# RWKV-7 chunks: two heads on the two halves of the partitions, and D taken as the transpose of Dt

**Profile.** How to read it: one execution, slowest core, us unless ns; L and a number is a source line. 1 busy time by engine, 2 the same in 40 slices (tenths; PEclk the granted TensorE clock), 3 DMA queues, 4 the chain that set the end, 5 groups by cost and what they waited for, 6 DMA issues and landing times. The chain is left out here.

```text
span 3813.6 us, 56873 instructions
## 1 busy us (share of the span) xinstructions
PE 3457.8 (91%) x21905; PEld 2909.4 (76%) x21906; DVE 1685.5 (44%) x3936; ACT 718.2 (19%) x1508; POOL 342.8 (9%) x467
## 2 busy tenths in 40 slices
PE   7959999988989979889894999999999999999996
PEld 4547777745856848758542999999999999999985
DVE  3416576515344353353366444444444444443321
ACT  2213343312122221121121111111111111110100
POOL 0000000000101102001112000000011111001100
PEclk9975577688778777787796999999999999999998
DMA  2020000010000000000242899999989998888751
GB/s 105 0 56 1 1 1 1 1 32 16 1 17 1 1 17 1 1 17 1 97 174 88 268 301 300 300 297 297 299 279 301 296 298 265 280 288 252 235 162 27
DMA packets 389553, 512.42 MB, mean 134 GB/s; under 512 B 20616, under 2 KB 300840, under 8 KB 389416
## 3 DMA queue, kind: packets, MB, share of 16 engines
q1 hardware_dynamic: 369128, 441.24, 35.2%
q0 software_dynamic: 18848, 64.53, 6.5%
q10 hardware_dynamic: 1440, 4.74, 0.3%
HBM read 472.42 MB, written 38.04 MB: 134 GB/s over the span
## 5 line engine op out<-in xcount | busy, mean ns | idle before, releaser
L517 PE MATMUL x_PU<-x_hT,w 128*128 128x128 f32 (+5 forms) x8192 | 1018.4, 288 | 38.4 <-issue 38.4
L517 PEld LDWEIGHTS x_PU<-x_hT,w 128*128 128x128 f32 x8192 | 1004.8, 193 | 53.1 <-issue 46.0
L550 PE MATMUL x_PY<-x_act_T,x_w 128*128 128x128 f32 (+5 forms) x4096 | 519.4, 285 | 0.0
L550 PEld LDWEIGHTS x_PY<-x_act_T,x_w 128*128 128x128 f32 x4096 | 502.8, 191 | 3.1
L658 DVE TENSOR_SCALAR x_glu<-x_PU,x_bias 128x256 f32<-128x256 f32 x256 | 123.8, 484 | 529.9 <-PE x_PU L517 529.9
L630 ACT ACTIVATE x_sig<-x_glu 128x256 f32<-128x256 f32 x256 | 106.7, 417 | 1326.7 <-DVE x_glu L658 1326.7
L675 DVE TENSOR_SCALAR x_yT<-x_PY,x_bias 128x256 f32<-128x256 f32 x256 | 112.1, 479 | 382.1 <-PE x_PY L550 382.1
L731 POOL DMA_INDIRECT out_rows<-x_ysb,x_idx_out x54 | 86.7, 1605 | 1412.8 <-DVE x_ysb L687 1283.0
L1652 PE MATMUL f_PX<-xnT,f_W 128*128 128x512 f32 x384 | 175.7, 619 | 17.6 <-DMA f_W<-in_w_in 17.6
L1652 PEld LDWEIGHTS f_PX<-xnT,f_W 128*128 128x128 f32 x384 | 75.7, 198 | 119.1 <-issue 96.0
L921 PE MATMUL p_PP<-w_nsa,xnT 128*128 128x512 f32 (+1 forms) x384 | 141.7, 529 | 3.0 <-ACT gates L962 1.5
(11 more groups left out here) (896 smaller groups left out, 4757.4 us busy)
## 6 DMA issues: line engine op xcount, KB each, us to landing
w<-in_moe_w SPq DMA_DIRECT2D x256, 1024.0 KB, 7.7
x_w<-in_moe_w SPq DMA_DIRECT2D x64, 2048.0 KB, 7.7
f_W<-in_w_in SPq DMA_DIRECT2D x12, 512.0 KB
w_nsa<-in_w_in SPq DMA_DIRECT2D x8, 652.0 KB, 13.4
yT<-in_x SPq DMA_DIRECT2D x8, 512.0 KB, 6.4
c_W<-in_nsa_cmp_w SPq DMA_DIRECT2D x2, 2048.0 KB
wout<-in_w_out SPq DMA_DIRECT2D x8, 512.0 KB, 13.8
x<-in_x ACTq DMA_DIRECT2D x8, 512.0 KB
```

The costliest lines, as they stand in the source:

```text
L517: last = nc.tensor.matmul(PU[:, c % 4, side, 0:N], w1[c // 2][:, k, side, (c % 2) * P:(c % 2 + 1) * P], hT[:, k, 0:N], start=(k == 0), sto ...
L550: last = nc.tensor.matmul(PY[:, pair % 2, c % 2, 0:N], w2[c // 4][:, k, (c % 4) * P:(c % 4 + 1) * P], act_T[:, k, 0:N], start=(k == 0), st ...
```

**Starting point.**

| what | value |
|---|---|
| median of 3 runs | 3837.24 us (3775.1 to 3846.66) |
| profiled execution, its own time | 3815.45 us |
| span of the profiled execution | 3813.6 us, mean granted clock 0.862 |
| PE busy | 3457.8 us (91%) |
| PEld busy | 2909.4 us (76%) |
| DVE busy | 1685.5 us (44%) |
| ACT busy | 718.2 us (19%) |
| POOL busy | 342.8 us (9%) |

**Reference program.**

```python
def step(state, inp):
    r_t, w_t, k_t, v_t, av_t, bv_t = inp
    sa = jnp.einsum('bhij,bhj->bhi', state, av_t)
    state = state * w_t[:, :, None, :] + sa[..., :, None] * bv_t[..., None, :] + v_t[..., :, None] * k_t[..., None, :]
    y_t = jnp.einsum('bhij,bhj->bhi', state, r_t)
    return state, y_t
xs = tuple(jnp.swapaxes(t, 0, 1) for t in (rh, decay, kh, vh, a_vec, b_vec))
_, y = lax.scan(step, jnp.zeros((B, H, N, N), f32), xs)
```

**Change tried.** Three things change together in the chunks phase. `D` of the next level is no longer updated by a product and an addition; `Dt` is updated first, transposed on TensorE, and copied to `D` by ScalarE, so a level has three parts instead of two. The two heads of a pair lie on partitions 0 to 63 and 64 to 127 of the maps, the state and `qt`, instead of side by side on partitions 0 to 63. The products with an identity that added `ar` to `qt` and the decay `dc` to the map `g` are gone: VectorE adds `ar` to `qt`, and forms `HD = ST * last + H` ahead of each state step. `LV` lies beside `A` in `tk`, so W and Z of a head come from one product of 128 columns.

```diff
@@ features_phase
-            link(nc.vector.tensor_tensor(F["dc"][:, :, :], R["ident2"][:, None, :].broadcast_to([P, NCH, CH]), last_c, ALU.mult))
+            nc.vector.tensor_copy(F["last"][:, :], cum[:, :, CH])
@@ chunks_phase
-        K_LV, K_W, K_MAPS, K_STATE, K_OUT = range(3 + 2 * LEVELS, 8 + 2 * LEVELS)
+        K_LV, K_W, K_MAPS, K_STATE, K_OUT = range(2 + 3 * LEVELS, 7 + 3 * LEVELS)
+        (BE, KE, V, A, LV) = range(5)
+        maps = lambda B, c: B["DD"][:, 2 * P:3 * P] if c else B["S"][1][:, 0:P]
+        out = lambda B, hh: B["S"][1][:, 2 * P:2 * P + CH] if hh else B["DD"][:, 0:CH]
@@ TensorE, step
-                    last = nc.tensor.matmul(B["S"][1][0:CH, hh * CH:(hh + 1) * CH],
-                                            F["gh"][:, t, c, 2 * hh * CH:(2 * hh + 1) * CH], ST[:, 2 * t + c, hh, :],
-                                            start=True, stop=True)
+                    last = nc.tensor.matmul(B["S"][0][rows(hh), P + c * CH:P + (c + 1) * CH], F["g"][rows(hh), t, c, :],
+                                            ST[rows(hh), 2 * t + c, :], start=True, stop=True)
@@ TensorE, k == 0
-                    if n:
-                        pe.wait_ge(q["q_out"], 3 * n)
@@ TensorE, levels
+                    elif part == 2:
+                        pe.wait_ge(q["dt_ready"], LEVELS * n + l + 1)
+                        for hh in range(2):
+                            last = nc.tensor.transpose(B["X"][:, (2 + hh) * P:(3 + hh) * P], Dt[:, hh, :], T["ident"][:, :])
+                        last.then_inc(q["d_done"], 1)
                     else:
                         pe.wait_ge(q["p_out"], LEVELS * n + l + 1)
-                        if l:
-                            pe.wait_ge(q["dt_ready"], LEVELS * n + l)
-                        if l < LEVELS - 1:
-
-                            for hh in range(2):
-                                last = nc.tensor.matmul(B["X"][:, (2 + hh) * P:(3 + hh) * P], Dt[:, hh, :], B["Ps"][:, hh, :],
-                                                        start=True, stop=True)
-                            last.then_inc(q["d_done"], 1)
                         for hh in range(2):
                             last = nc.tensor.matmul(B["DD"][:, hh * P:(hh + 1) * P], B["Ps"][:, hh, :], Dt[:, hh, :],
                                                     start=True, stop=True)
@@ TensorE, K_W
-                        nc.tensor.matmul(B["S"][1][:, 2 * hh * CH:(2 * hh + 1) * CH], Dt[:, hh, :], tk[:, 0, rows(hh)],
-                                         start=True, stop=True)
-                        last = nc.tensor.matmul(B["S"][1][:, (2 * hh + 1) * CH:(2 * hh + 2) * CH], Dt[:, hh, :],
-                                                B["LV"][:, hh, :], start=True, stop=True)
+                        last = nc.tensor.matmul(B["S"][1][:, hh * P:(hh + 1) * P], Dt[:, hh, :],
+                                                tk[:, hh, A:LV + 1, :], start=True, stop=True)
@@ TensorE, K_MAPS
-                        o = B["S"][0][0:CH, hh * P:(hh + 1) * P]
-                        nc.tensor.matmul(o, WZ[:, hh, 0, :], sc[:, hh, 1, :], start=True, stop=False)
-                        last = nc.tensor.matmul(o, T["ident"][:, rows(hh)], F["ar"][:, 1, tok], start=False, stop=True)
+                        last = nc.tensor.matmul(B["S"][0][rows(hh), 0:P], WZ[:, hh, 0, :], sc[:, hh, 1, :], start=True, stop=True)
...
-                            nc.tensor.matmul(g, WZ[half, hh, 0, :], tk[half, 1, rows(hh)], start=True, stop=False)
-                            nc.tensor.matmul(g, T["ident"][:, rows(hh)], F["dc"][:, 2 * t + c, :], start=False, stop=True)
+                            nc.tensor.matmul(maps(B, c)[rows(hh), 0:CH], WZ[half, hh, 0, :], tk[half, hh, BE, :],
+                                             start=True, stop=True)
@@ ScalarE
+                elif 3 <= k < K_LV and (k - 3) % 3 == 2:
+                    l = (k - 3) // 3
+                    act.wait_ge(q["d_done"], (LEVELS - 1) * n + l + 1)
+                    nc.scalar.activation(B["D"][:, :, :], quad(B["X"][:, 2 * P:4 * P]), ACT.Copy).then_inc(q["d_back"], 1)
...
-                    act.wait_ge(q["q_done"], 3 * n + 1)
-                    nc.scalar.activation(F["qt"][:, t, :, :], quad(B["S"][0][0:CH, 0:2 * P]), ACT.Copy).then_inc(q["q_out"], 1)
@@ VectorE, add
+                dve.wait_ge(q["g_out"], 2 * (t // 2) + c + 1)
+                dve.wait_ge(chain["state_added"], at + 1)
+                nc.vector.scalar_tensor_tensor(out=B["HD"][:, :], in0=ST[:, at, :], scalar=F["last"][:, at:at + 1],
+                                               in1=maps(B, c)[:, CH:2 * CH], op0=ALU.mult, op1=ALU.add
+                                               ).then_inc(q["h_added"], 1)
+                dve.wait_ge(q["h_added"], 2 * (t // 2) + c + 1)
                 dve.wait_ge(chain["state_done"], at + 1)
@@ VectorE, levels
-                    if l < LEVELS - 1:
-                        dve.wait_ge(q["d_done"], (LEVELS - 1) * n + l + 1)
-                        nc.vector.tensor_tensor(D[:, :, :], quad(B["X"][:, 2 * P:4 * P]), D[:, :, :], ALU.add
-                                                ).then_inc(q["d_ready"], 1)
@@ VectorE, K_MAPS
+                    dve.wait_ge(q["q_done"], 3 * n + 1)
+                    nc.vector.tensor_tensor(F["qt"][:, t, :], B["S"][0][:, 0:P], F["ar"][:, 1, t * P:(t + 1) * P], ALU.add
+                                            ).then_inc(q["q_out"], 1)
```

More of the change, by code:

```diff
@@ L1580, in _ @@
             rest(1)
-            dve.wait_ge(q["l_rest"], 16 * 9)
+            dve.wait_ge(q["l_rest"], 16 * 8)
             nc.vector.tensor_scalar(R["omcols"][:, :, :], R["cols"][:, :, :], -1.0, 1.0, ALU.mult, ALU.add)
@@ L1756, in chunks_phase @@
     with ExitStack() as ctx:
-        names = ("turned turned_out scored masked rest_masked levels d_first d_turned p_done p_out d_done d_ready dt_done dt_ready "
-                 "lv_done lv_out w_done w_out q_done q_out y_done y_out link").split()
+        names = ("turned turned_out scored masked rest_masked levels d_first d_turned p_done p_out d_done d_ready d_back dt_done dt_ready "
+                 "lv_done lv_out w_done w_out q_done q_out g_out h_added y_done y_out link").split()
         chain = sems(nc, ctx, " ".join(["state_done state_added"] + [f"{x}_{n}" for x in "ab" for n in names]), f"k{p}_")
@@ L1765, in chunks_phase @@
             streams.append({
-                "tk": sb("tk", [P, 4, P]), "sc": sb("sc", [P, 2, 4, P]), "mt": sb("mt", [P, LEVELS, 2, P]),
+                "tk": sb("tk", [P, 2, 5, CH]), "HD": sb("HD", [P, CH]), "sc": sb("sc", [P, 2, 4, P]), "mt": sb("mt", [P, LEVELS, 2, P]),
                 "D": sb("D", [P, 2, P]), "Dt": sb("Dt", [P, 2, P]), "Ps": sb("Ps", [P, 2, P]),
-                "LV": sb("LV", [P, 2, CH]), "WZ": sb("WZ", [P, 2, 2, CH]),
+                "WZ": sb("WZ", [P, 2, 2, CH]),
                 "S": [pb("S0"), pb("S1")], "X": pb("X"), "DD": pb("DD"),
@@ L1802, in stage @@
                 if k == 0:
-                    if n:
-                        pe.wait_ge(q["q_out"], 3 * n)
-                    for j, src in enumerate((F["ar"][:, 0, tok], F["be"][:, tok], F["ke"][:, tok], F["v"][:, tok])):
+                    for j, src in enumerate((F["be"][:, tok], F["ke"][:, tok], F["v"][:, tok], F["ar"][:, 0, tok])):
                         last = nc.tensor.transpose(B["X"][:, j * P:(j + 1) * P], src, T["ident"][:, :])
@@ L1813, in stage @@
                         pe.wait_ge(chain["state_added"], 2 * t - 1)
+                        pe.wait_ge(q["y_out"], n)
                     for hh in range(2):
@@ L1816, in stage @@
                                          start=True, stop=True)
-                        last = nc.tensor.matmul(B["S"][hh][:, 2 * P:4 * P], F["kt"][rows(hh), tok], F["ar"][rows(hh), :, tok],
-                                                start=True, stop=True)
-                        last.then_inc(q["scored"], 1)
+                    for hh in range(2):
+                        nc.tensor.matmul(B["S"][hh][:, 2 * P:4 * P], F["kt"][rows(hh), tok], F["ar"][rows(hh), :, tok],
+                                         start=True, stop=True).then_inc(q["scored"], 1)
                 elif k == 2:
-                    if n:
-                        pe.wait_ge(q["y_out"], n)
                     pe.wait_ge(q["d_first"], n + 1)
@@ L1827, in stage @@
                     last.then_inc(q["d_turned"], 1)
[L1828 to L1831, removed]
+                elif k < K_LV:
+                    l, part = (k - 3) // 3, (k - 3) % 3
+                    if part == 0:
+                        if l:
+                            pe.wait_ge(q["d_back"], (LEVELS - 1) * n + l)
+                        else:
+                            pe.wait_ge(q["d_ready"], n + 1)
                         pe.wait_ge(q["levels"], LEVELS * n + l + 1)
@@ L1855, in stage @@
                     for hh in range(2):
```

(71 more changed lines are left out.)

10 lines of the change are left out of this document (2 added, 8 removed).

**After the run.** Faster: a run takes 3.9% less time than it did.

The changed kernel took 3683.32 us (median of 4 runs, 3636.09 to 3732.53) beside 3820.01 us for the kernel before. The ratio is 0.961, 95% interval 0.952 to 0.970: faster by nearly 4%. The ratio is taken from the fast executions alone, three of six of the changed kernel (3636 to 3649 us) against two of the kernel before (3775 and 3803 us), a gain of 148 us; the profiled execution after is one of the slower three. The prediction was 3788 us, and the low end of its range was 3730 us.

What follows compares the result with a forecast made beforehand. TensorE was taken to bound the chunk phases: 5.1 us saved in tails less 1.7 us lost in levels, net 3.4 us per round, 54 us over 16 rounds. From 3837 us, less something for exposed waits: 3788 us, range 3730 to 3868.

Steps and rivals of the forecast that it cites:

- TensorE sets the pace in the chunk phases: RWKV chunk phase: TensorE is busy 11.92 of 12 us in the levels and 19.53 of 20 us in a round's tail.
- the tail saves 1.7 us for stream a: Tail of a round: fewer identity products and half the issues behind W save 1.7 us per stream at full clock.
- Stream b's tail is at half clock, so it saves double: Stream b's tail, mostly at half clock, saves twice the 1.7 us; both streams' tails save 5.1 us per round.
- The levels lose 0.4 us in each of four, 1.7 us per round: Levels: the transpose lengthens the path from 2.97 to 3.4 us; four levels lose about 0.4 us each.
- The hops: Product-and-copy steps of a level: 1.14 us for P, the second alike, the transposing one about 1.0 us.
- The extra operations on VectorE hide beside TensorE: Extra DVE operations, HD and the sum for qt, hide beside TensorE, with no time charged.
- The strongest way to the other side: Levels: clock stays low, about 4.4 us per level, rounds lose some 7 us, kernel about 3865 us; no separate chance given.
- A phase of about 163 us: Chunk phases: each takes about 163 us and holds four rounds; four phases make 16 rounds.

**Why the prediction was wrong.**

The main cause of the measured 0.961: before, the products for the maps alternated between two shapes on TensorE, 64x64 and 128x64, and every change of shape cost about 0.15 us at full clock. The change takes the 128-row identity products out from between the 64-row ones. Stream a's products for qt and maps fell from 4.03 to 1.37 us a round and stream b's from 6.94 to 1.47 us, together 8.1 us, in a round that lost 7.4 us. The changes of shape are the largest part that was measured alone; the heads on the two halves come next, by the estimate below. In the kernel before, giving the decay's identity products 64 rows instead of 128, and nothing else, cut the chunk phases from 717.2 to 630.5 us and the kernel to 3704 to 3736 us, where the kernel before took 3766 to 3866 us beside it (in half of the cases that kernel adds the other head's decay, with the same number and size of products). In the changed kernel, putting the identity products back between the others cost 98 us in the chunk phases (594.9 to 693.4 us); putting the same ones back in a group ahead of the others gave 597.4 us.

The account of the chunk phases, from one profiled execution of each kernel: the transposed D costs 49 us (594.9 us with it, 546.0 us with the product put back; put into the kernel before, it cost 38 us), so the rest of the change is worth 171 us (717.2 to 546.0 us). Of these, 87 us are the changes of shape, with the higher clock that follows. The other 84 us (630.5 to 546.0 us) come with the heads on the two halves, the merged product for W and the absent identity products together, and how they divide wasn't tried by itself. An estimate: the changed kernel with its identity products put back at 64 rows took 601.6 us, the kernel before with the same 64-row products 630.5 us. That is 29 us less, although its levels cost 38 to 49 us more, so the halves and the merged W are worth some 67 to 78 us, nearly as much as the changes of shape.

The Trainium skill, "TensorEngine Tiling (Array Packing)", section Tiling Modes, says that changing the tiling mode, not just the tile, drains the TensorE. This case's traces agree that such a change costs time: a 64*64 product starts 0.11 us after another one, and a 128*64 product between two of them has 0.25 us ahead of it and 0.26 us behind it.

Point by point:

- **TensorE sets the pace in the chunk phases, and the tail of a round (all behind the levels) is where the change saves.** Right in the main, with two waits for VectorE told below. The transpose alone, put into the kernel before, made it slower (1.008, 1.004 to 1.013); the whole gain is in the tail.
- **Without its identity products and with half the issues for W, the tail saves 1.7 us for stream a.** This step failed. The 0.45 us for W came out (0.89 to 0.44 us). The six identity products were charged 1.26 us, the durations of their weight loads, with nothing for alternating; the products for qt and maps fell by 2.66 us. The starts of neighbours were the thing to read: one decay product between two 64-row ones put their starts 0.51 us apart, where 0.11 us is usual. Of the 2.66 us, 1.19 us are the changes of shape (4.03 to 2.84 us, by the 64-row edit in the kernel before). The identity products themselves, at 64 rows for the decay, are 0.69 us (2.06 us with them in the changed kernel, 1.37 us without). The other 0.78 us lie between those two kernels with 64-row products (2.84 to 2.06 us); they differ in the tail above all by the heads on the two halves, whose products then start 0.06 us apart instead of 0.11 us. This last part is read from two kernels that also differ in the levels, and wasn't isolated.
- **Stream b's tail is at half clock, so it saves double.** Half right, and too small again: the half clock itself mostly went away. Stream b's maps took 6.8 us or more in all 16 rounds before, and 1.36 to 1.38 us in 12 of 16 after, the time of full clock. The mean granted clock over three rounds rose from 0.77 to 0.86. With the identity products back between the others, 10 of 16 were at half clock again.
- **The levels lose 0.4 us in each of four, 1.7 us per round.** The mechanism is right, the size half of the truth: with the product put back, a round was 3.2 us shorter, and with the transpose put into the kernel before 2.3 us longer. The hops were summed to 1.14 + 1.14 + 1.0 = 3.3 us and called 3.4 us. In the last two of the four levels, at full clock, the period went from 2.97 to 3.40 us as predicted. The second went from 3.07 to about 4.3 us or more in 12 of 16 rounds (4.48 us in the one shown), because its TensorE work runs at half clock; 4.4 us was the prediction's own number for a level at half clock. In the first, from 5.69 to 6.75 us, the transpose stands in TensorE's program order behind stream b's first transposes, and these wait on VectorE.
- **The extra operations on VectorE hide beside TensorE.** This failed too. The second `HD` of a tile is formed from a map that now lies in the same tile `DD` as the outputs, and the kernel makes TensorE wait for it before the output products. For stream b this sum stands in VectorE's order behind stream a's masking. TensorE waits 2.0 us there in three of four rounds, 24 us in the kernel, and no such wait stands in the trace of the kernel before. What its removal would bring wasn't tried.
- **The strongest way to the other side: the clock stays low in the levels.** It happened in part, in one or two levels per round, and was outweighed by the clock won in the tail, which the prediction didn't consider. Its 7 us per round don't follow from its 4.4 us per level either: four levels of 4.4 instead of 2.97 us make 5.7 us.
- **A phase of about 163 us.** The four phases before took 178 to 181 us. The sum doesn't use this number.

The wait that costs the first level, in the timeline of the kernel after:

```profile
1506.26 0.53 PEld L1846 LDWEIGHTS k2a_DD<-k2a_Dt,k2a_Ps 128*128 128x128 f32 x4 [0.65 <-issue]
...
1508.30 0.42 DVE L1978 TENSOR_TENSOR k2a_Dt<-k2a_DD,k2a_Dt 128x256 f32<-128x256 f32 x1
1508.32 0.20 PEld L1822 LDWEIGHTS k2b_DD<-ident,k2b_Dt 128*128 128x128 f32 x2 [1.54 <-DVE k2b_Dt L1964]
1508.78 0.20 PEld L1841 LDWEIGHTS k2a_X<-ident,k2a_Dt 128*128 128x128 f32 x2 [0.26 <-DVE k2a_Dt L1978]
```

TensorE stood idle for 1.54 us at stream b's transposes, and VectorE reached stream a's addition at 1508.30 only, after stream b's masking.

The wait for `HD`, in another round of the kernel after:

```profile
1422.34 0.19 PEld L1796 LDWEIGHTS k2b_S<-rw_ST,rw_g 64*64 64x64 f32 x4 [0.33 <-issue]
...
1423.49 0.83 DVE L1964 TENSOR_TENSOR k2a_Dt<-k2a_Dt,ident 128x256 f32<-128x256 f32 x1
1424.36 0.28 DVE L1943 SCALAR_TENSOR_TENSOR k2b_HD<-rw_ST,rw_last,k2b_DD 128x64 f32<-128x64 f32 x1
...
1424.69 0.50 PEld L1888 LDWEIGHTS k2b_DD<-k2b_WZ,k2b_sc 128*128 128x128 f32 x2 [2.16 <-DVE k2b_HD L1943]
```

The sum of a round, measured: qt and maps 8.1 us less, four levels of stream a 3.2 us more (14.5 to 17.7 us), and 2.4 us less in the rest, the remainder of 7.4 us. The rest has the merged product for W (0.89 us of issue became 0.44 us for stream a) and other tail work that now comes before the clock falls, less the 1.5 us that the wait for `HD` costs in the mean of a round. Predicted were 5.1 us less in the tails and 1.7 us more in the levels.

What stays open: why exactly the granted clock fell where it did. Between kernels that differ in the changes of shape alone it stayed up longer with fewer of them (in the chunk phases 0.829 against 0.761 in the kernel before, 0.889 and 0.891 against 0.816 in the changed one). It isn't the only influence: the changed kernel itself, with the fewest products, had 0.861. What in the tail brings the clock down wasn't tried by itself.

**What to carry to other kernels.**

On TensorE, cost small products by the distance between the starts of neighbours, and look at the shapes (rows*columns) in program order: a product of another shape in a row of equal ones costs its passes and two changes. Group products by shape, or give the odd one its neighbours' shape, before rewriting any layout. And try the parts of a change singly: here one part of the change, the transpose for D, cost 38 to 49 us in the chunk phases, and without it the kernel took 3636 us instead of 3683 us in the median, though the intervals of the two overlap.

**What the runs showed of the hardware that was not expected.**

- A change between 64*64 and 128*64 products cost 0.14 to 0.15 us at full clock. At half clock stream b's maps fell from 6.8 us to 5.13 us by the eight changes fewer, about 0.21 us for each.
- The same number of products, with fewer changes of shape between them, left TensorE at the higher clock for longer: three rounds of the third pair had a mean granted clock of 0.79 with the 128-row products between the others (first line below) and of 0.88 with them grouped (second line).

```profile
1407.60:1538.40 130.80, 117.07 (x780) 89.58 (x780) 39.63 (x110) 31.71 (x89) 23.28 (x30) 0.79 0.00 1
```

```profile
1391.50:1501.20 109.70, 96.54 (x780) 76.63 (x780) 39.43 (x109) 31.71 (x89) 23.27 (x30) 0.88 0.00 1
```

780 matmul instructions in both, 131 us against 110 us. Of the 6.0 us that a round lost by the grouping, 4.4 us are in the products for qt and maps, of which stream b's were mostly at half clock with the products between the others; the rest lies elsewhere in the round. This is one profiled execution of each.
